# The expert stage of a hybrid decoder step: expert results stored at the head of the next turn, a root table fetched in every turn, and a TensorE loop without its back-edge hint

### Which function is being tuned?

```python
def moe(h, rw, rb, w1, w3, w2):
    ...
    logits = t.astype(F32) @ rw.astype(F32) + rb.astype(F32)
    top_v, top_i = lax.top_k(logits, TOP_K)
    gates = jax.nn.softmax(top_v, axis=-1)
    combine = jnp.sum(jax.nn.one_hot(top_i, N_EXPERTS, dtype=F32) * gates[..., None], axis=1)
    out = jnp.zeros((t.shape[0], d), F32)
    for e in range(N_EXPERTS):
        out = out + combine[:, e:e + 1] * swiglu(t, w1[e], w3[e], w2[e]).astype(F32)
...
            x = x + moe(h, p['router_w'][i], p['router_b'][i], p['moe_w1'][i], p['moe_w3'][i], p['moe_w2'][i])
    y = rmsnorm(x, p['norm_final'])
```

### Which lines change?

The store of an expert's results moves from the end of its turn to the head of the next one, where the half of `ys` that the turn before filled is stored; in the first turn this stores zeros, set by a memset of VectorE, into a block of 96 rows that is added at the table's start, and all row numbers move up by 96. The last expert's results are no longer stored. ScalarE's small root, which makes it fetch the table for roots, moves from behind the loop into each turn, behind the SiLU. TensorE's loop loses the hint on its back edge. VectorE's add for the third row block moves behind the final step of the first.

```diff
...
 CHUNKS = 24
 MOE_RING = 16
 WIN1_COLS = (512, 1024, 768, 1280, 0, 256)
-ROWS = (3 * NE + 1) * CAP
+ROWS = (3 * NE + 2) * CAP
 WINDOWS = (2, 4, 8, 16)
 PST = max(WINDOWS) - 1
 CK = 31
...
                 for j in range(2):
                     taken(pool, ("xtok", c, j))
             pairs = pool.value_load(rounds[0:1, 0:1], min_val=NE // 2, max_val=3 * NE // 2)
-            stores = pool.value_load(rounds[0:1, 1:2], min_val=NE // 2 - 1, max_val=3 * NE // 2 - 1)
             pool.wait_ge(sem("ys_out0"), pool.snap(pairs * 64) + 1)
-            pool.wait_ge(sem("ys_out1"), pool.snap(stores * 64) + 1)
+            pool.wait_ge(sem("ys_out1"), pool.snap(pairs * 64) + 1)
             pool.sem_inc(sem("ys_stored"), 1)
             for c in range(3):
                 n = P if c < 2 else NB
...
             turned_last = [("xtok",) + cj for cj in XTOK]
             early = [key for key in turned_last if G[key] % BANKS < 3]
             late = [key for key in turned_last if G[key] % BANKS >= 3]
-            with nc.Fori(0, turns, engines=[mybir.EngineType.PE], hint_back_edge=True) as turn:
+            with nc.Fori(0, turns, engines=[mybir.EngineType.PE]) as turn:
                 for e in range(NE):
 
                     def arrive(j):
...
             def rows_load(m):
 
                 for d in range(4):
-                    act.dma_start(xe[32 * d:32 * d + 32, :, :], xg_slots[:, bass.ds(m, 1), :, d * 256:(d + 1) * 256].rearrange("s n j c -> s (n j) c"))\
+                    act.dma_start(xe[32 * d:32 * d + 32, :, :], xg_slots[:, bass.ds(m + 1, 1), :, d * 256:(d + 1) * 256].rearrange("s n j c -> s (n j) c"))\
                         .then_inc(sem("rows_in"), 16)
 
             act.wait_ge(sem("rounds_known"), 1)
...
             with act.Fori(0, pairs) as pair:
                 for h in range(2):
                     n = pair * 2 + h
+                    act.wait_ge(sem("ys_low"), n + 1)
+                    act.wait_ge(sem("ys_high"), n + 1)
+                    for d in range(4):
+                        act.dma_start(xg_slots[:, bass.ds(n, 1), :, d * 256:(d + 1) * 256].rearrange("s n j c -> s (n j) c"),
+                                      ys[32 * d:32 * d + 32, 1 - h, :].rearrange("s (j c) -> s j c", j=SETS)).then_inc(sem(f"ys_out{1 - h}"), 16)
                     act.wait_ge(sem("hg_ready"), n + 1)
                     rows_load(n + 1)
                     act.wait_ge(sem("gate_full"), n + 1)
                     af(tok[:, :, :], psum[:, 0:SETS, 0:FQ], ACT.Silu).then_inc(sem("silu_tok"), 1)
+                    af(small[:, 0:1], eps[:, 0:1], ACT.Sqrt, scale=1.0, bias=eps[:, 0:1])
                     act.wait_ge(sem("down_full"), n + 1)
-                    act.wait_ge(sem(f"ys_out{h}"), pair * 64 + 1)
+                    act.wait_ge(sem(f"ys_out{h}"), pair * 64 + (64 * h + 1))
                     af(ys[:, h, 0:512], psum[:, 6, :], ACT.Copy).then_inc(sem("ys_low"), 1)
-                    act.wait_ge(sem("ys_low"), n + 2)
-                    act.wait_ge(sem("ys_high"), n + 2)
-                    for d in range(4):
-                        act.dma_start(xg_slots[:, bass.ds(n, 1), :, d * 256:(d + 1) * 256].rearrange("s n j c -> s (n j) c"),
-                                      ys[32 * d:32 * d + 32, h, :].rearrange("s (j c) -> s j c", j=SETS)).then_inc(sem(f"ys_out{h}"), 16)
-            af(small[:, 0:1], eps[:, 0:1], ACT.Sqrt, scale=1.0, bias=eps[:, 0:1])
             for c in range(3):
                 n = P if c < 2 else NB
                 act.wait_ge(sem("fin_sum"), c + 1)
...
             v.memset(idxf[:, 2, :], 0.0)
             v.memset(slot[:, 2, :], 0.0)
             iota8 = const("iota")[:, 0:NE].unsqueeze(1).to_broadcast([P, 3, NE])
-            step(v.tensor_scalar(base8, const("iota")[:, 0:NE], float(CAP), None, ALU.mult))
+            step(v.tensor_scalar(base8, const("iota")[:, 0:NE], float(CAP), float(CAP), ALU.mult, ALU.add))
             taken(dve, ("ss", FFN_NORM[1]))
             v.reciprocal(frs[:, 0:2], frs[:, 0:2])
             v.reciprocal(frs[0:NB, 2:3], frs[0:NB, 2:3]).then_inc(sem("frs_ready"), 1)
...
             step(v.tensor_reduce(rowf[:, :, 1:2], lg[:, :, :], AX, ALU.add))
             v.tensor_copy(rowi[:, :, :], rowf[:, :, :]).then_inc(sem("rows_known"), 1)
 
-            dve.sem_inc(sem("ys_high"), 1)
+            v.memset(ys[:, 1, :], 0.0).then_inc(sem("ys_high"), 1)
 
             def turned(src, n):
 
...
             step(v.reciprocal(gt[:, :, 2:3], gt[:, :, 2:3]))
             step(v.tensor_tensor(gt[:, :, 3:4], gt[:, :, 1:2], gt[:, :, 2:3], ALU.mult))
 
-            step(v.tensor_scalar(cnts[:, 0:1], cnts[:, 3:4], float(2 * CAP), float(-CAP), ALU.mult, ALU.add))
+            step(v.tensor_scalar(cnts[:, 0:1], cnts[:, 3:4], float(2 * CAP), None, ALU.mult))
             step(v.tensor_scalar(rel[:, :, :], rowf[:, :, :], cnts[:, 0:1], None, ALU.subtract))
             step(v.tensor_scalar(in_last[:, :, :], rel[:, :, :], 0.0, None, ALU.is_ge))
             v.tensor_scalar(rowe[:, :, :], rowf[:, :, :], -1.0, float(ROWS - 1), ALU.mult, ALU.add)
...
                     dve.wait_ge(sem("rows_in"), n * 64 + 64)
                     v.transpose(by_set(hg[:, 1 - h, :, :]), turned(xe[:, :, :], KT)).then_inc(sem("hg_ready"), 1)
                     dve.wait_ge(sem("down_full"), n + 1)
-                    dve.wait_ge(sem(f"ys_out{h}"), pair * 64 + 1)
+                    dve.wait_ge(sem(f"ys_out{h}"), pair * 64 + (64 * h + 1))
                     v.tensor_copy(ys[:, h, 512:768], psum[:, 7, 0:256]).then_inc(sem("ys_high"), 1)
 
             def combine(c):
...
 
             combine(0)
             combine(1)
-            combine(2)
             dve.wait_ge(sem("ost_in"), 80)
             final(0)
+            combine(2)
             final(1)
             final(2)
```

### What does the profiler show before the change?

How to read it: one execution, slowest core, us unless ns; L and a number is a source line. 1 busy time by engine, 2 the same in 40 slices (tenths; PEclk the granted TensorE clock), 3 DMA queues, 4 the chain that set the end, 5 groups by cost and what they waited for, 6 DMA issues and landing times.

```text
span 1438.2 us, 24938 instructions
## 1 busy us (share of the span) xinstructions
PE 1397.2 (97%) x10738; PEld 963.9 (67%) x10738; DVE 479.8 (33%) x1260; ACT 198.3 (14%) x411; POOL 157.4 (11%) x168
## 2 busy tenths in 40 slices
PE   7999999899999999999999999999999999999996
PEld 5888767688876888888888787684434434434434
DVE  4265675630162311422149835331110110110103
ACT  2121112201041100000010312222000000000001
POOL 3002523500010200000000100101000000000036
PEclk9999999999999999999999999999999999999998
DMA  9743554574475698444444455697999999999992
GB/s 268 246 136 114 167 155 137 195 275 157 152 270 187 251 386 284 135 142 136 149 150 156 151 192 186 224 393 296 382 406 405 417 406 406 417 405 408 415 396 83
DMA packets 165602, 368.03 MB, mean 256 GB/s; under 512 B 9251, under 2 KB 123195, under 8 KB 159200
## 3 DMA queue, kind: packets, MB, share of 16 engines
q1 hardware_dynamic: 139064, 288.93, 54.7%
q0 software_dynamic: 19264, 71.23, 14.4%
q10 hardware_dynamic: 7168, 6.30, 1.4%
HBM read 338.74 MB, written 28.49 MB: 255 GB/s over the span
## 4 chain that ended last, share of the span: by engine, by line
PE 92%; DVE 3%; issue 2%; DMA 1%; ACT 1%; POOL 0%; SPq 0%; ACTq 0%; DVEq 0%; POOLq 0%
PE psum L908 31%; PE psum L1477 19%; PE psum L1349 11%; PE psum L1485 10%; PE psum L1229 8%; PE psum L978 3%; PE psum L1264 1%; PE psum L1277 1%; DMA ring<-in_cache_mem_v_dram 1%; PE psum L1029 1%; DVE arena L2498 1%; PE psum L1057 1%; PE psum L1313 0%; PE psum L933 0%; PE psum L1077 0%
## 5 line engine op out<-in xcount | busy, mean ns | idle before, releaser
L908 PE MATMUL psum<-hT,ring 128*128 128x264 f32 (+1 forms) x1008 | 233.5, 394 | 1.7 <-ACT hT L1573 1.1
L908 PE MATMUL psum<-arena,ring 128*128 128x264 f32 x992 | 225.3, 390 | 1.5 <-ACT arena L1754 0.8
L908 PEld LDWEIGHTS psum<-hT,ring 128*128 128x128 f32 (+1 forms) x1008 | 193.6, 193 | 39.5 <-issue 3.2
L908 PEld LDWEIGHTS psum<-arena,ring 128*128 128x128 f32 x992 | 189.9, 192 | 35.2 <-issue 1.2
L1477 PE MATMUL psum<-ring,arena 128*32 128x448 f32 x2112 | 200.8, 539 | 0.0
L1349 PE MATMUL psum<-hT,ring 128*128 128x264 f32 x704 | 157.1, 386 | 0.0
L1477 PEld LDWEIGHTS psum<-ring,arena 128*32 128x32 f32 x2112 | 68.6, 110 | 128.0 <-issue 127.3
L1349 PEld LDWEIGHTS psum<-hT,ring 128*128 128x128 f32 x704 | 133.7, 190 | 22.8
L1229 PE MATMUL psum<-ring,arena 128*128 128x256 f32 x512 | 115.0, 385 | 0.0
L1229 PEld LDWEIGHTS psum<-ring,arena 128*128 128x128 f32 x512 | 97.7, 192 | 19.4 <-issue 6.1
L1876 DVE TENSOR_TENSOR arena<-psum,rstd 128x264 f32<-128x264 f32 (+3 forms) x113 | 42.0, 392 | 194.0 <-PE psum L1349 110.9
(11 more groups left out here) (446 smaller groups left out, 1129.0 us busy)
## 6 DMA issues: line engine op xcount, KB each, us to landing
ring<-in_moe_w_dram SPq DMA_DIRECT2D x88, 896.0 KB, 14.0
arena<-in_moe_w_dram SPq DMA_DIRECT2D x40, 896.0 KB, 13.1
ring<-in_ffn_w_dram SPq DMA_DIRECT2D x30, 1024.0 KB, 5.3
ring<-in_moe_w_dram SPq DMA_DIRECT2D x28, 1024.0 KB, 17.3
ring<-in_w_in_even_dram SPq DMA_DIRECT2D x22, 1024.0 KB, 6.1
arena<-in_moe_w_dram SPq DMA_DIRECT2D x20, 1024.0 KB, 15.6
ring<-in_cache_mem_k_dram POOLq DMA_DIRECT2D x12, 1024.0 KB, 10.5
ring<-in_cache_mem_v_dram POOLq DMA_DIRECT2D x12, 1024.0 KB, 5.4
```

Of the source, the lines that this page charges most:

```text
L908: ins = mm(outs_[m][0:mw, 0:T], wv[:, k, m * mw:(m + 1) * mw], rhs(base + k), start=(base + k == 0), stop=(kc == len(chunks) - 1 and k == ...
```

### How long did it take before?

| | before |
|---|---|
| median of 3 runs | 1439.8 us |
| the profiled execution's own time | 1440.01 us |
| its span in the profile | 1438.2 us |
| TensorE products busy | 1397.2 us (97%) |
| VectorE busy | 479.8 us (33%) |
| ScalarE busy | 198.3 us (14%) |
| GpSimd busy | 157.4 us (11%) |
| mean granted TensorE clock | 0.989 |
| HBM traffic over the span | 255 GB/s |

### What happened to the run time?

New time over old: 0.9965, so close to no change.

The kernel after takes 1436.8 us (median of 13 runs, 1433.05 to 1437.86), the kernel before 1442.89 us in the 13 runs beside it (1438.98 to 1445.32). The ratio is 0.9965 with a 95% interval of 0.9951 to 0.9979: about 5.05 us less (0.0035 x 1442.89). The profiled executions are 1434.5 us against 1438.2 us.

The account below looks back on a forecast made before the run. The prediction took the experts' stage, about 980 to 1419 us, as bound by TensorE, with the tail deciding the gain: 1439.8 - 2.7 + 0.3 = 1437.4 us, 0.17% less, range 1435.6 to 1440.5.

Parts of the forecast that it names:

- The products behind the loop stall for 2.67 us: Last combination: after ten products TensorE stands still 2.67 us with nothing to wait for; the other 62 take 5.57 us.
- Minus 2.7 us for the gap: Last combination behind the experts' loop: TensorE's idle gap goes, taking 2.7 us off 1439.8 us.
- Plus 0.3 us for VectorE's add of the third row block: Tail on VectorE: third add behind the first final step; its root ends 0.3 us after VectorE is free, adding 0.3 us.
- ScalarE's issues and table load would stand in the way of the earlier combination: Tail: four issues and a table load, over at 1424.7 us, would block a combination ready near 1423.2 us; the change removes them.
- The table loads in every turn, the moved stores and the memset are hidden: Experts' stage: two 1.28 us loads and four more store issues hide before 1016.80 us; the memset in VectorE's 3.36 us wait.
- The rival: Loop exit: untaken branch itself drops what was fetched, gap stays, later add costs 0.5 us, time 1440.3 us; no own chance.
- No row offers 1.6 us more than the gap: Whole kernel: a gain over 0.3% would need 1.6 us more than the gap holds; chance of faster 0.07.

### Why the prediction had the cause and half the size

The forecast was 2.4 us less, 0.17%; the paired runs gave 5.05 us less, 0.35% (ratio 0.9965, interval 0.9951 to 0.9979). That the measured 1436.8 us lies close to the forecast 1437.4 us is partly luck: the forecast counted from a median of 1439.8 us in three runs, and the kernel before took 1442.89 us in the runs beside the kernel after.

The main cause is the hint on the back edge of TensorE's loop. With these inputs the loop runs once, so the hinted edge is never taken. Taken away alone from the kernel before, it gave a ratio of 0.9953 (0.9933 to 0.9973); put back into the kernel after, it left 1.0003 (0.9982 to 1.0024).

- *The products behind the loop stall for 2.67 us, and the stall goes with the hint.* Right. Without the hint TensorE runs all 72 products of the last combination at a stretch; with the hint put back the gap is there again, 2.6 us.
- *Minus 2.7 us for the gap.* The cause was right, but this term was too small, and it is where most of the size was missed: from the first product of the last combination to the add that waits for the end of it, 9.46 us (1419.98 to 1429.44) became 4.42 us (1420.91 to 1425.33), that is 5.04 us less. The forecast took the 5.57 us of the 62 products behind the gap as their fixed price. But the granted clock stood at 0.54 and 0.61 for the first 4 us of them, and at 1.00 before the gap and in all 72 products of the kernel after. A kernel without the hint in which TensorE was made to pause for 2.67 us at the same place by a semaphore had the same 5.53 us for these products, at a clock of 0.64 and 0.51, and the same end (18.84 us from the last expert's copy, against 18.86 us). By the starts of the products, 3.24 of the 5.04 us are the later start of the eleventh product (the idle 2.67 us, and 0.57 us of overlap lost as the first ten ran out) and 1.80 us are the clock, in the next 38 products. So the stall cost nearly twice its own length.
- *Plus 0.3 us for VectorE's add of the third row block, which moves behind the first block's final step.* Not borne out: put back to its old place, the add waits for GpSimd, which has that block's rows ready 0.49 us after VectorE is free, and the end is 14.43 us instead of 14.24 us. The sign was likely the other way, but 0.19 us by one profile of each is little. Against the kernel before, VectorE's stretch from the second block's add on did grow, from 6.49 us (1429.44 to 1435.93) to 6.97 us (1425.33 to 1432.30): the first final step took 1.52 us instead of 1.28 us while GpSimd was at work, and the third stood 0.16 us for its root, as the forecast had it with 0.3 us. But in the one profile of it the old order saved nothing.
- *ScalarE's issues and table load would stand in the way of the earlier combination.* They do hold the first square back, by 1.91 us in the kernel with the hint alone taken away, but the end pays little for it: 14.62 us there, 14.24 us with all of the change. All the other edits together are worth those 0.38 us of the end, by these profiles, and the whole runs show no gain from them (ratio 0.9953 for the hint alone, 0.9965 for all of the change, with intervals that overlap).
- *The table loads in every turn, the moved stores and the memset are hidden.* Right: from the first gate to the last copy 439.21 us against 439.14 us, though ScalarE is busy 16.3 us longer.
- *The rival: the untaken branch itself drops what was fetched, so the gap stays, and the later add costs 0.5 us.* Ruled out for the gap, which went with the hint. With the hint put back and all else of the change kept, the end was 19.0 us against 18.86 us before, 0.14 us more and not 0.5 us.
- *No row offers 1.6 us more than the gap.* Wrong. The loop's entry gave 0.56 us (TensorE's idle ahead of the first gate fell from 1.97 to 1.41 us, and rose to 2.0 us when the hint was put back), and the half clock behind the gap (1.80 us) and the lost overlap (0.57 us) gave the rest. Faster by over 0.3% was given a chance of 0.07, and the measured ratio lies there by a little; its interval has both sides of that bound.

The parts add up: 4.62 us at the end and 0.56 us at the entry are 5.2 us, against 5.05 us by the ratio.

### What carries over to other kernels?

A gap of TensorE inside a run of products is priced with the clock behind it: read the granted clock of the stretch after the gap, and where it is low, count the products there at the pace that like products have at full clock. Where a loop runs once or seldom, look at its entry and exit for idle time that nothing releases, and try the loop without the hint. Before a saving on another engine at the end is counted, ask which engine comes last once the main wait is gone; here it was GpSimd or a root, and the lighter ScalarE gave only a few tenths of a microsecond.

### What did the runs show of the hardware?

Behind an idle time of TensorE of 2.67 us the granted clock stood at 0.54 and 0.61 for the next 4 us of products and then at 1.00 again; behind 2.67 us of waiting for a semaphore it stood at 0.64 and 0.51. A hint on a back edge that was never taken cost time at both ends of the loop, 0.56 us at the entry and 2.6 to 2.7 us behind the exit. A change of ScalarE's table took 1.28 us, with the next activation right behind it (load at 1006.34 us, SiLU at 1007.63 us), and 11 more of them cost nothing to be seen beside a busy TensorE (439.21 us for the eight experts against 439.14 us).
